# First attention of a two-layer block: where the inverse sums of the softmax are applied

## The chip, the cores and the metric

The kernel runs on one core of a Trainium2 chip. The metric is the device time of one execution in microseconds (us). Five engines work side by side, each in the order of its own queue, and wait for each other by semaphores: TensorE (PE in the profile, its weight loads PEld), VectorE (DVE), ScalarE (ACT), GpSimd (POOL), and SyncE (SP), which issues transfers. Matrix products land in eight PSUM banks of 128 partitions by 512 float32, called bank 0 to 7.

## The reference

Two transformer blocks follow one another on x of 512 rows by 1024 columns, all in float32: a gated FFN, a mixer, a gated FFN, and in the second block a mixer and an FFN. The change lies in the first mixer's attention, which has 8 heads of 64:

```python
s = jnp.einsum('bqhd,bkhd->bhqk', qb, kb).astype(jnp.float32) * scale + bias
valid = (c * CHUNK + kpos - pad) >= 0
s = jnp.where(valid[None, None], s, NEG_INF)
p = jax.nn.softmax(s, axis=-1)
return jnp.einsum('bhqk,bkhd->bqhd', p.astype(vb.dtype), vb)
```

Each chunk of 64 rows sees itself and the eight chunks before it, so at 512 rows all rows before it. Beside the attention the mixer pools the projection u over windows of 2, 4, 8 and 16 rows; both results go through the output product w_out.

## The kernel before

**Products.** The large products are split in three: each float32 operand is divided into a rounded part ("hi", made by ACT, L659 for weights) and a rest ("lo", made by DVE, L1206), and PE adds hi by hi, hi by lo and lo by hi (split3, L389, L392, L393).

**Units.** The attention stage goes through 16 units w: pair of heads p = w // 4, query tile q = w % 4 of 128 rows, and n = (q + 1) * 128 keys. A unit has two halves u = 2 * w + c, one for each head of the pair. Its steps, each with its engine and line:

- a_scores (PE, L2164): the scores of both heads into bank 4 and bank 5.
- a_min_of (DVE, L1392): adds the bias, keeps the result in a_s, and takes the row minimum (the scores carry a minus sign) into a_min.
- a_expo (ACT, L816): exp into a_p (three buffers in turn), the row sums into a_sum.
- a_turn (PE, L2216): transposes the blocks of a_p into bank 6 (even head) and bank 7 (odd head).
- a_turned_even (ACT, L825) and a_turned_odd (DVE, L1416): copy them to SBUF.
- a_weigh (PE, L2175; for the last pair a_weigh_cols, L2186): values times transposed probabilities, into bank p % 2, when all four units of the pair are turned.

**Normalization before.** The probabilities stay unnormalized up to here. Once a pair's four units are through exp, a_invert (DVE, L1400) takes the reciprocals of 8 columns of sums, a_spread_sums (PE, L2227) spreads them with 8 products over 64 partitions each into bank 2, a_spread_copy (ACT, L844) copies that to SBUF (a_bc, in the buffer sq_sum), and a_norm (DVE, L1408) multiplies the pair's bank with it into a_full (in the buffer sq). a_pair_hi (ACT, L848) and a_pair_lo (DVE, L1420) split a_full for the output product.

**Order.** All queues are written out by hand. In slot w, PE does the scores of w, a product of the pair before, the transposes of w - 1, and one or two steps (three matmuls each) of the projection u as filling, from the table fill = (2, 2, 2, 2, 2, 2, 2, 1, 1, 2, 2, 1, 1, 2, 0, 0); in slots 5, 9 and 13 it ends with a spreading block, and the last one stands behind the transposes of unit 15. DVE does in slot w the two minima of w, the odd copy of w - 1, and at times a tile of u (u_tile, L1429), a pool rest (pooled_lo, L1424) or a weight rest (L1206). ACT does the first exp of w, the even copy of w - 1, the second exp, and at times a hi part. POOL sums the pooling windows (L1888 to L1892) as soon as a tile of u is there. At the end come four pooling products with their scaled splits (ACT L870, DVE L1457), then the output product out1, whose first steps need these splits and whose last need those of the heads.

Of the kernel before, what the change touches and what calls it, by code (L numbers as in the profile page):

```python
# [24 lines left out]
P = 128  # L25
# [103 lines left out]
def build(nc, t):  # L129
    with ExitStack() as ctx:  # L130
# [67 lines left out]
        with ExitStack() as s:  # L198
# [6 lines left out]
            with ExitStack() as s2:  # L205
# [6 lines left out]
                a_full, a_bc = sq, sq_sum  # L212
# [289 lines left out]
        a_recip, a_spread, a_spread_out, a_normed = sem("sums_inverted"), sem("inverses_spread"), sem("inverses_copied"), sem("head_out_normed")  # L502
# [105 lines left out]
        def _(act):  # L608
# [231 lines left out]
            def a_spread_copy(p):  # L840
                act.wait_ge(a_spread, p + 1)
                if p >= 2:
                    act.wait_ge(a_normed, p - 1)
                act.copy(a_bc[:, p % 2, :], bank[2][:]).then_inc(a_spread_out, 1)  # L844

            def a_pair_hi(p):
                act.wait_ge(a_normed, p + 1)
                act.copy(part[1][:, p, :], a_full[:, p % 2, :]).then_inc(a_ohi, 1)  # L848

            for w in range(2 * HEADS):  # L850
# [7 lines left out]
                if w >= 5 and q == 1:  # L858
                    a_spread_copy(p - 1)
                if w == 10:  # L860
                    a_pair_hi(0)
# [11 lines left out]
            a_pair_hi(1)  # L873
            pool_out_hi(0)
            a_turned_even(2 * HEADS - 1)
            a_spread_copy(3)
# [309 lines left out]
        def _(dve):  # L1186
# [209 lines left out]
            def a_invert(p):  # L1396

                dve.wait_ge(a_exp, 8 * p + 8)
                by_head = lambda a: a[:, 8 * p:8 * p + 8].rearrange("p (q c) -> p c q", c=2)
                dve.reciprocal(a_rec[:, 8 * p:8 * p + 8].rearrange("p (c q) -> p c q", c=2), by_head(a_sum)).then_inc(a_recip, 1)  # L1400

            def a_norm(p):

                dve.wait_ge(a_weighed, 8 * p + 8)
                dve.wait_ge(a_spread_out, p + 1)
                if p >= 2:
                    dve.wait_ge(a_olo, p - 1)
                dve.tensor_tensor(a_full[:, p % 2, :], bank[p % 2][:], a_bc[:, p % 2, :], ALU.mult).then_inc(a_normed, 1)  # L1408
# [23 lines left out]
            for w in range(2 * HEADS):  # L1432
# [3 lines left out]
                if w >= 5 and q == 1:  # L1436
                    a_invert(p - 1)
# [8 lines left out]
                if w == 10:  # L1446
                    a_pair_lo(0)
# [12 lines left out]
            a_norm(2)  # L1460
            a_invert(3)
            pooled_lo(3)
            a_pair_lo(1)
# [5 lines left out]
            a_norm(3)  # L1469
# [465 lines left out]
        def _(pe):  # L1935
# [231 lines left out]
            def a_weigh(p, k):  # L2167

                if k == 0:
                    pe.wait_ge(a_thi, 4 * p + 4)  # L2170
                    pe.wait_ge(a_tlo, 4 * p + 4)
                    if p >= 2:
                        pe.wait_ge(a_normed, p - 1)
# [4 lines left out]
            def a_weigh_cols(p, q0, q1):  # L2178
# [3 lines left out]
                if q0 == 0:  # L2182
                    pe.wait_ge(a_normed, p - 1)
# [34 lines left out]

            def a_spread_sums(p):

                pe.wait_ge(a_recip, p + 1)
                if p >= 1:
                    pe.wait_ge(a_spread_out, p)
                for q in range(TT):
                    for c in range(2):
                        at = 8 * p + TT * c + q
                        mm = pe.matmul(bank[2][64 * c:64 * (c + 1), q * P:(q + 1) * P], a_rec[:, at:at + 1].broadcast_to([P, 64]),  # L2227
# [403 lines left out]
```

## Time and profile before

| | us |
|---|---|
| median of 3 runs (lowest, highest) | 1528.36 (1528.14, 1530.84) |
| the profiled execution | 1528.63 |
| its span in the trace | 1526.9 |
| PE busy | 1507.2 (99%) |
| DVE busy | 748.5 (49%) |
| ACT busy | 579.2 (38%) |
| POOL busy | 123.8 (8%) |

The profile is of one execution. Its span runs from the first to the last instruction; 1.7 us of the profiled time lie around it. The first attention fills the stretch from 459.5 to 521.3 us. A line number names the line of the kernel that issued an instruction. In the chain of waits each piece begins where the one before it ends, so that the pieces add up to the time that passed; on PE a piece runs from the end of the matmuls before to its own end. A half of a PE product on float32 operands may show as two matmuls, so that a spreading block of 8 products shows as 16.

### The profile page before, as it was taken

Reading aid. Unit: us, or ns where it says so; the run is one execution under the profiler, and the core shown is the slowest. Engines: PE = TensorE matmul, PEld = TensorE weight load, DVE = VectorE, ACT = ScalarE, POOL = GpSimd, SP = SyncE. Lnnn points to the kernel's source line nnn. Section 1 sums busy time; section 2 is a strip of 40 time slices with the busy share of each in tenths; the row PEclk is TensorE's granted clock in tenths of the full one; section 3 lists DMA queues with packets and bytes.
Section 4 is the critical chain, followed back from the end, with each engine's and each line's share of the span. In section 5 each row is a group of like instructions: output and inputs, shape, how many; then the busy total and the mean of one; then the engine's idle time right before and its main releaser. Section 6 shows DMA issues by size and latency. Waiting matters only on the chain.

```text
span 1526.9 us, 18908 instructions
## 1 busy us (share of the span) xinstructions
PE 1507.2 (99%) x6986; PEld 1233.7 (81%) x6986; DVE 748.5 (49%) x1070; ACT 579.2 (38%) x943; POOL 123.8 (8%) x102
## 2 busy tenths in 40 slices
PE   9999999999999999999999999999999999999998
PEld 7888888887886688888888888887788888888886
DVE  5444433347345654444323456776566542244434
ACT  5323221224325533323211356666745443124322
POOL 0000000002005120000000024255000000000000
PEclk9999999999999999999999999999999999999999
DMA  6333353334221233333333333620233332333332
GB/s 189 96 99 95 97 138 101 96 98 124 87 83 45 58 108 88 95 98 96 98 97 98 96 106 101 189 83 30 82 108 109 102 96 97 97 97 96 96 97 97
DMA packets 247833, 151.19 MB, mean 99 GB/s; under 512 B 18128, under 2 KB 230752, under 8 KB 247520
## 3 DMA queue, kind: packets, MB, share of 16 engines
q1 hardware_dynamic: 234432, 143.67, 31.9%
q10 hardware_dynamic: 13344, 6.75, 1.7%
q8 instruction: 36, 0.59, 0.2%
q14 instruction: 21, 0.17, 0.0%
HBM read 144.10 MB, written 5.78 MB: 98 GB/s over the span
## 4 chain that ended last, share of the span: by engine, by line
PE 92%; DVE 3%; ACT 2%; issue 1%; DMA 1%; SPq 0%; DVEq 0%; ACTq 0%
PE bank L389 29%; PE bank L393 28%; PE bank L392 28%; DVE w_low L1206 1%; PE bank L2164 1%; PE bank L2216 1%; DMA region_f<-in_x 1%; PE bank L2175 1%; PE bank L2395 0%; PE bank L2103 0%; PE bank L2248 0%; ACT w_high L659 0%; DMA rope_w<-rope_y 0%; PE bank L2227 0%; PE bank L1960 0%
## 5 line engine op out<-in xcount | busy, mean ns | idle before, releaser
L389 PE MATMUL bank<-region,w_high 128*128 128x512 f32 x1484 | 582.4, 392 | 4.5 <-DVE region L1260 1.4
L393 PE MATMUL bank<-region,w_low 128*128 128x512 f32 x1484 | 576.4, 388 | 0.0
L392 PE MATMUL bank<-region,w_high 128*128 128x512 f32 x1484 | 576.2, 388 | 0.0
L1206 DVE TENSOR_TENSOR w_low<-w_raw,w_high 128x1024 fp32r<-128x1024 f32 (+1 forms) x257 | 333.7, 1304 | 146.5 <-ACT w_high L659 142.4
L659 ACT CAST w_high<-w_raw 128x1024 fp32r<-128x1024 f32 (+1 forms) x259 | 265.5, 1027 | 261.2 <-DMA w_raw<-in_ffn_w_down 107.5
L389 PEld LDWEIGHTS bank<-region,w_high 128*128 128x128 f32 x1484 | 278.9, 188 | 64.7 <-DVE w_low L1206 3.1
L393 PEld LDWEIGHTS bank<-region,w_low 128*128 128x128 f32 x1484 | 278.7, 188 | 58.0
L392 PEld LDWEIGHTS bank<-region,w_high 128*128 128x128 f32 x1484 | 278.9, 188 | 55.3
L389 PE MATMUL bank<-w_high,region 128*128 128x512 f32 x416 | 164.3, 395 | 2.4 <-ACT x L986 1.5
L393 PE MATMUL bank<-w_high,region 128*128 128x512 f32 x416 | 162.2, 390 | 0.0
L392 PE MATMUL bank<-w_low,region 128*128 128x512 f32 x416 | 162.0, 389 | 0.0
L713 ACT CAST region<-ff_t 128x512 f32 (+1 forms) x76 | 47.3, 622 | 206.2 <-DVE ff_t L1251 202.5
L1248 DVE TENSOR_TENSOR ff_u<-bank,rstd 128x512 f32<-128x512 f32 x44 | 30.4, 692 | 152.0 <-PE bank L393 152.0
L389 PEld LDWEIGHTS bank<-w_high,region 128*128 128x128 f32 x416 | 78.1, 188 | 19.4 <-ACT x L986 2.4
L393 PEld LDWEIGHTS bank<-w_high,region 128*128 128x128 f32 x416 | 78.1, 188 | 16.6
L392 PEld LDWEIGHTS bank<-w_low,region 128*128 128x128 f32 x416 | 78.2, 188 | 15.5
L1245 DVE TENSOR_TENSOR ff_z<-bank,rstd 128x512 f32<-128x512 f32 x44 | 30.4, 691 | 98.6 <-PE bank L393 90.6
L1260 DVE TENSOR_TENSOR region<-ff_t,region 128x512 f32 (+1 forms) x76 | 52.3, 689 | 52.0 <-ACT region L713 52.0
L1281 DVE SCALAR_TENSOR_TENSOR x<-bank,x 128x512 f32<-128x512 f32 x24 | 16.6, 690 | 124.0 <-PE bank L393 123.9
L702 ACT ACTIVATE ff_s<-ff_z 128x512 f32<-128x512 f32 x44 | 27.8, 632 | 126.0 <-DVE ff_z L1245 126.0
L1868 POOL COPY sq_sum<-sq 128x512 f32<-128x512 f32 x4 | 2.5, 628 | 697.2 <-ACT sq L672 697.2
L711 ACT ACTIVATE ff_t<-ff_z 128x512 f32<-128x512 f32 x32 | 20.2, 632 | 98.1 <-DVE ff_z L1258 98.1
(273 smaller groups left out, 1203.5 us busy)
## 6 DMA issues: line engine op xcount, KB each, us to landing
w_raw<-in_ffn_w_down SPq DMA_DIRECT2D x48, 512.0 KB, 4.0
w_raw<-in_ffn_w_gate SPq DMA_DIRECT2D x44, 512.0 KB, 3.8
w_raw<-in_ffn_w_up SPq DMA_DIRECT2D x44, 512.0 KB, 3.8
w_raw<-in_w_in SPq DMA_DIRECT2D x40, 512.0 KB, 4.0
w_raw<-in_w_up SPq DMA_DIRECT2D x32, 512.0 KB, 4.0
w_raw<-in_w_down SPq DMA_DIRECT2D x32, 512.0 KB, 3.3
w_raw<-in_w_out SPq DMA_DIRECT2D x16, 512.0 KB, 3.9
region_f<-in_x SPq DMA_DIRECT2D x4, 512.0 KB, 7.3
```

What stands on the lines that cost most here:

```text
L389: mm = pe.matmul(out, a_hi, b_hi, start=start, stop=False)
L392: pe.matmul(out, a_hi, b_lo, start=False, stop=False)
L393: return pe.matmul(out, a_lo, b_hi, start=False, stop=stop)
L659: last = act.copy(piece(w_high[b % RING]), piece(w_raw[b % RING]))
L702: act.activation(ff_s[:, j % 2, :], ff_z[:, j % 2, :], ACT.Silu).then_inc(s_ready, 1)
L711: act.activation(ff_t[:, j % 2, :], ff_z[:, j % 2, :], ACT.Square).then_inc(t_ready, 1)
L713: act.copy(dst[:, bass.ds(idx, 1), :] if it is not None else dst[:, idx, :], ff_t[:, j % 2, :]).then_inc(hid_hi, 1)
L1206: last = dve.tensor_tensor(low, piece(w_raw[b % RING]), piece(w_high[b % RING]).bitcast(F32), ALU.subtract)
L1245: dve.tensor_tensor(ff_z[:, j % 2, :], bank[r % BANKS][:], rstd[:], ALU.mult).then_inc(z_ready, 1)
L1248: dve.tensor_tensor(ff_u[:, j % 2, :], bank[(r + 1) % BANKS][:], rstd[:], ALU.mult).then_inc(acc_free, 2)
L1260: dve.tensor_tensor(low_of(dst, place, idx, it), ff_t[:, j % 2, :], place.bitcast(F32), ALU.subtract).then_inc(hid_done, 1)
L1281: dve.scalar_tensor_tensor(x[:, n, :], acc[:], 0.5, x[:, n, :], ALU.mult, ALU.add).then_inc(acc_free, 1)
```

## The change

The probabilities are scaled before they are transposed: for each unit DVE takes the reciprocals of its two columns of sums as soon as both exps are done, waits for them, and multiplies both halves of a_p in place (a_norm(w), two TENSOR_SCALAR instructions of n columns). The transposes wait for these (semaphore a_normed) instead of for exp. The steps a_invert, a_spread_sums, a_spread_copy and the old a_norm fall away, with a_full and a_bc. The head outputs come out of the banks as they are: a_pair_hi and a_pair_lo read the bank, and PE waits for a_pair_lo instead of for the old a_norm before it uses that bank again. a_pair_hi moves from slot 10 to slots 9 and 13 on ACT, a_pair_lo to slots 10 and 14 on DVE. The core of the diff:

```diff
             def a_pair_hi(p):
-                act.wait_ge(a_normed, p + 1)
-                act.copy(part[1][:, p, :], a_full[:, p % 2, :]).then_inc(a_ohi, 1)
+
+                act.wait_ge(a_weighed, 8 * p + 8)
+                act.copy(part[1][:, p, :], bank[p % 2][:]).then_inc(a_ohi, 1)
...
-            def a_invert(p):
-
-                dve.wait_ge(a_exp, 8 * p + 8)
...
-            def a_norm(p):
-
-                dve.wait_ge(a_weighed, 8 * p + 8)
-                dve.wait_ge(a_spread_out, p + 1)
-                if p >= 2:
-                    dve.wait_ge(a_olo, p - 1)
-                dve.tensor_tensor(a_full[:, p % 2, :], bank[p % 2][:], a_bc[:, p % 2, :], ALU.mult).then_inc(a_normed, 1)
+            def a_norm(w):
+
+                n = (w % TT + 1) * P
+                dve.wait_ge(a_exp, 2 * w + 2)
+                link(dve.reciprocal(a_rec[:, 2 * w:2 * w + 2], a_sum[:, 2 * w:2 * w + 2]))
+                for u in (2 * w, 2 * w + 1):
+                    dve.tensor_scalar(a_p[:, u % 3, 0:n], a_p[:, u % 3, 0:n], a_rec[:, u:u + 1], None, ALU.mult).then_inc(a_normed, 1)
...
-                dve.tensor_tensor(part[1][:, 8 + p, :], a_full[:, p % 2, :], part[1][:, p, :].bitcast(F32), ALU.subtract).then_inc(a_olo, 1)
+                dve.tensor_tensor(part[1][:, 8 + p, :], bank[p % 2][:], part[1][:, p, :].bitcast(F32), ALU.subtract).then_inc(a_olo, 1)
...
                 if w >= 1:
                     a_turned_odd(w - 1)
+                a_norm(w)
                 if w == 8:
                     u_tile(2, bank[3])
-                if w >= 9 and q == 1:
-                    a_norm(p - 2)
-                if w == 10:
-                    a_pair_lo(0)
+                if w in (10, 14):
+                    a_pair_lo(p - 2)
...
-                    pe.wait_ge(a_exp, u + 1)
+                    pe.wait_ge(a_normed, u + 1)
...
-                if w >= 5 and q == 1:
-                    a_spread_sums(p - 1)
```

PE in slot 5, between the transposes of unit 4 (x2) and of unit 5 (x4); before:

```order
L2216 MATMUL bank<-const,a_p 128x128 x2
L389 MATMUL bank<-region,w_high 128x512
L392 MATMUL bank<-region,w_high 128x512
L393 MATMUL bank<-region,w_low 128x512
L389 MATMUL bank<-region,w_high 128x512
L392 MATMUL bank<-region,w_high 128x512
L393 MATMUL bank<-region,w_low 128x512
L2227 MATMUL bank<-const,a_rec 64x128 x8
L2164 MATMUL bank<-region_f 128x384 x2
L2175 MATMUL bank<-region_f 64x384 x2
L2216 MATMUL bank<-const,a_p 128x128 x4
```

and in the changed kernel (lines are numbered anew there: L2193 is a_turn, L2141 a_scores, L2152 a_weigh):

```order
L2193 MATMUL bank<-const,a_p 128x128 x2
L388 MATMUL bank<-region,w_high 128x512
L391 MATMUL bank<-region,w_high 128x512
L392 MATMUL bank<-region,w_low 128x512
L388 MATMUL bank<-region,w_high 128x512
L391 MATMUL bank<-region,w_high 128x512
L392 MATMUL bank<-region,w_low 128x512
L2141 MATMUL bank<-region_f 128x384 x2
L2152 MATMUL bank<-region_f 64x384 x2
L2193 MATMUL bank<-const,a_p 128x128 x4
```

The spreading block is gone, and everything else stands as it did. DVE from the second minimum of unit 10 to the first of unit 11; before:

```order
L1392 ISA a_s,a_min<-bank,bias 128x384
L1392 ISA a_min 128x1
L1416 COPY region_f<-bank 128x2x128
L1420 TENSOR_TENSOR region<-sq,region 128x512
L1392 ISA a_s,a_min<-bank,bias 128x512
```

and in the changed kernel (L1382 is a_min_of, L1400 a_turned_odd, L1390 and L1392 the new a_norm, L1404 a_pair_lo):

```order
L1382 ISA a_s,a_min<-bank,bias 128x384
L1382 ISA a_min 128x1
L1400 COPY region_f<-bank 128x2x128
L1390 RECIPROCAL a_rec<-a_sum 128x2
L1392 TENSOR_SCALAR a_p<-a_p,a_rec 128x384 x2
L1404 TENSOR_TENSOR region<-bank,region 128x512
L1382 ISA a_s,a_min<-bank,bias 128x512
```

Between the minima of one unit and those of the next stand now a reciprocal, which waits for ACT, and two scalings.

## Rows read from the trace of the kernel before

**Rows 1.** Page, part 1: busy us, share of the span, instructions of each engine
```profile
PE 1507.2 (99%) x6986; PEld 1233.7 (81%) x6986; DVE 748.5 (49%) x1070; ACT 579.2 (38%) x943; POOL 123.8 (8%) x102
```

**Rows 2.** Windows view, first attention: PE, PEld, DVE, ACT, POOL busy; PEclk; DMA; GB/s
```profile
459.50:521.30 61.80, 61.32 (x379) 37.06 (x378) 41.46 (x109) 38.98 (x102) 24.13 (x22) 1.00 0.15 41
```

**Rows 3.** Chain of waits, first attention: start us, us, what
```profile
469.27 0.80 PE bank L2216 x6
...
471.89 1.02 PE bank L2216 x8
...
483.99 0.80 PE bank L2216 x6
...
486.29 1.02 PE bank L2216 x8
...
491.41 1.02 PE bank L2227 x16
...
494.08 0.59 PE bank L2216 x4
...
508.36 1.06 PE bank L2164 x4
...
514.54 1.05 PE bank L2227 x16
```

**Rows 4.** Chain of waits, end of the same stage
```profile
515.61 0.59 ACT sq_sum L844
...
518.82 0.60 DVE sq L1408
```

**Rows 5.** Waits of PE's weight queue, 459 to 522: us, times, longest us
```profile
PEld bank L389 <- DVE region L1457: 0.5, 1, 0.5
```

**Rows 6.** Timeline of ACT, first attention: start us, us, operation, xcount
```profile
469.03 0.19 ACT L816 ACTIVATION_READ_ACCUMULATOR a_p<-a_s,a_min 128x1 f32 x1
...
485.26 0.72 ACT L816 ACTIVATE a_p<-a_s,a_min 128x512 f32<-128x512 f32 x1
...
485.88 0.19 ACT L816 ACTIVATION_READ_ACCUMULATOR a_p<-a_s,a_min 128x1 f32 x1
...
492.29 0.19 ACT L816 ACTIVATION_READ_ACCUMULATOR a_p<-a_s,a_min 128x1 f32 x1
...
505.81 0.19 ACT L816 ACTIVATION_READ_ACCUMULATOR a_p<-a_s,a_min 128x1 f32 x1
```

**Rows 7.** Timeline of DVE, first attention; in brackets idle time ahead and what ended it
```profile
483.44 0.69 DVE L1392 CUSTOM_DVE_ANT_0 a_s<-bank,bias 128x512 f32<-128x512 f32 x1 [1.55 <-PE bank L2164]
...
507.01 0.56 DVE L1392 CUSTOM_DVE_ANT_0 a_s<-bank,bias 128x384 f32<-128x384 f32 x1 [0.56 <-PE bank L2164]
...
507.97 0.09 DVE L1392 DVE_READ_ACCUMULATOR2_ANT a_min<- 128x1 f32 x1
```

**Rows 8.** Groups of DVE by line and form: count, busy us, mean ns
```profile
L1258 DVE TENSOR_SCALAR ff_z<-bank 128x512 f32<-128x512 f32 x32 | 22.1, 691 | 32.7 <-PE bank L393 32.7
...
L1366 DVE CAST head_rows<-const 128x512 fp32r<-128x512 f32 x1 | 0.4, 426 | 0.0
...
L1487 DVE CAST max_rows<-const 128x512 fp32r<-128x512 f32 x1 | 0.4, 412 | 0.0
```

**Rows 9.** Timelines of DVE and POOL, second attention
```profile
1007.39 0.16 DVE L1599 RECIPROCAL d_rec<-d_sum 128x1 f32<-128x1 f32 x1
...
1007.59 0.22 DVE L1600 SCALAR_TENSOR_TENSOR d_lam<-d_sum,neg_lam,d_rec 128x1 f32<-128x1 f32 x1
...
1020.11 0.88 DVE L1600 SCALAR_TENSOR_TENSOR d_lam<-d_sum,neg_lam,d_rec 128x1 f32<-128x1 f32 x1
...
1019.89 1.08 POOL L1924 TENSOR_TENSOR c_acc<-c_acc,x 128x509 f32<-128x509 f32 x1
```

**Rows 10.** Line L2216, weight loads of the transposes: ns min/median/max
```profile
L2216 PEld LDWEIGHTS bank<-const,a_p x80: 138/140/143, 463.0 to 514.2; 128*128 128x128 f32 x80
```

More of the change, by code:

```diff
@@ L211, in build @@
                 a_rec = sb("a_rec", [P, 4 * HEADS], F32, s2)
-                a_full, a_bc = sq, sq_sum
         with ExitStack() as s:
@@ L501, in build @@
             "turned_lo", "values_weighed", "head_out_hi", "head_out_lo"))
-        a_recip, a_spread, a_spread_out, a_normed = sem("sums_inverted"), sem("inverses_spread"), sem("inverses_copied"), sem("head_out_normed")
+        a_normed = sem("probs_normed")
         far_copied = sem("far_copied")
@@ L838, in pooled_hi @@
                 act.copy(part[1][:, 4 + j, :], u_pad[:, 3 - j, PAD:]).then_inc(pd_hi, 1)
-            def a_spread_copy(p):
-                act.wait_ge(a_spread, p + 1)
-                if p >= 2:
-                    act.wait_ge(a_normed, p - 1)
-                act.copy(a_bc[:, p % 2, :], bank[2][:]).then_inc(a_spread_out, 1)
             def a_pair_hi(p):
-                act.wait_ge(a_normed, p + 1)
-                act.copy(part[1][:, p, :], a_full[:, p % 2, :]).then_inc(a_ohi, 1)
+                act.wait_ge(a_weighed, 8 * p + 8)
+                act.copy(part[1][:, p, :], bank[p % 2][:]).then_inc(a_ohi, 1)
             for w in range(2 * HEADS):
@@ L857, in _ @@
                     bias_load(2 * p + q + 1)
-                if w >= 5 and q == 1:
-                    a_spread_copy(p - 1)
-                if w == 10:
-                    a_pair_hi(0)
+                if w in (9, 13):
+                    a_pair_hi(p - 2)
                 if w in (5, 8, 12):
@@ L872, in _ @@
             pooled_hi(3)
-            a_pair_hi(1)
             pool_out_hi(0)
             a_turned_even(2 * HEADS - 1)
-            a_spread_copy(3)
             a_pair_hi(2)
@@ L1435, in _ @@
                     u_tile(w // 5 + 1, bank[3])
-                if w >= 5 and q == 1:
-                    a_invert(p - 1)
                 a_min_of(2 * w)
@@ L1458, in pool_out_lo @@
                                          ALU.mult, ALU.subtract).then_inc(acc_free, 1)
-            a_norm(2)
-            a_invert(3)
             pooled_lo(3)
-            a_pair_lo(1)
             a_turned_odd(2 * HEADS - 1)
@@ L1468, in _ @@
             pool_out_lo(2)
-            a_norm(3)
             split_lo(BLK["poolw"] + AHEAD)
@@ L2172, in a_weigh @@
                     if p >= 2:
-                        pe.wait_ge(a_normed, p - 1)
+                        pe.wait_ge(a_olo, p - 1)
                 for c in range(2):
@@ L2182, in a_weigh_cols @@
                 if q0 == 0:
-                    pe.wait_ge(a_normed, p - 1)
+                    pe.wait_ge(a_olo, p - 1)
                 for k in range(q1):
@@ L2217, in a_turn @@
                     mm.then_inc(a_turned, 1)
[L2219 to L2227, printed above, removed]
-                                       CI(C_IDENT), start=True, stop=True)
-                mm.then_inc(a_spread, 1)
             def d_turn(w):
@@ L2264, in _ @@
                 side_steps("u", DT + sum(fill[:w]), DT + sum(fill[:w + 1]), x_in1)
-                if w >= 5 and q == 1:
-                    a_spread_sums(p - 1)
             a_weigh(2, TT - 1)
@@ L2270, in _ @@
             a_turn(2 * HEADS - 1)
-            a_spread_sums(3)
             pool_product(1)
@@ L2277, in mixed_in @@
                 if k == 7:
-                    pe.wait_ge(a_normed, 3)
+                    pe.wait_ge(a_olo, 3)
                 if k >= 4:
```

4 lines of the change are left out of this document (removed).

## The prediction

> **What bounds the kernel now.** I read the busy line of the page first: PE works 99% of the span, DVE 49%, ACT 38% [rows 1]. So work taken off PE is worth its full time, and time in which PE waits costs its full time, while work on DVE and ACT is free until PE waits for it. Next comes the stretch of the first attention alone: in its 61.8 us PE is busy 61.32, DVE 41.46, ACT 38.98, POOL 24.13, at a granted clock of 1.00 [rows 2]. PE hardly pauses there either. The third view is the chain of waits through it: it runs on PE from the first scores to 515.6 us, and every spreading block (L2227) stands on it with its whole length [rows 3]. Only behind the last spreading block does it leave PE, go through the ACT copy L844 and the DVE product L1408 [rows 4], and come back to PE when a DVE rest (L1457) is done; PE's weight queue waited 0.5 us for that one [rows 5].
>
> I number the units of the stage w = 0 to 15, as the loop does: pair of heads w // 4, query tile w % 4, so 128, 256, 384 or 512 keys, two heads each. The ring of a unit is: scores (PE), bias and minimum (DVE), exp (ACT), transposes (PE), copies (ACT for the even head, DVE for the odd one).
>
> **What the change removes.** Four spreading blocks, all on the chain: 1.02 us each for the first three (they are alike, one is shown) and 1.05 for the last [rows 3], 4.1 us in all. At the end of the stage the copy L844 and the product L1408 go, both on the chain there with 0.59 and 0.60 us [rows 4]; they end behind a PE that would be 1.05 earlier, so I expect the 0.5 us wait [rows 5] to go too. Its bounds are 0 and 0.5; I take 0.5, since more was removed on that detour than the wait is long. The whole gain is 4.6 us. The head outputs are then rounded from the bank instead of from SBUF: same count, same size, off the path, so nothing.
>
> **What it adds.** On DVE, for each of 16 units, a reciprocal of two columns, a wait for it, and two in-place scalings of the probabilities; the transposes now wait for the scalings instead of for exp. Four reciprocals and four 512-column products leave DVE.
>
> The reciprocal's wait for the second exp blocks DVE's queue: behind it stand the minima of the next unit (for which ACT waits), and every few units a weight rest, a pool tile or a u_pad tile. PE's waits for a bank (for the rest of the pair before last instead of for the product) fall on a step at least two units old, so I cost them at nothing: the work between covers them.
>
> Price of a scaling: no row shows a TENSOR_SCALAR from SBUF to SBUF on 128 partitions. Nearest is the one-source CAST from SBUF to SBUF, 128x512, 0.41 to 0.43 us; the same TENSOR_SCALAR from a bank takes 0.69 [rows 8]. These are my bounds. I take a value near the cast, because source and place are its own, with a little for the per-partition scalar: 0.47 for 512 columns, 0.40, 0.31 and 0.24 for 384, 256 and 128 (estimates, scaled from the cast with a fixed part of 0.15 to 0.2). The Trainium skill, "VectorE: DVE Perf Modes", section "Mode 2×_2P — use both read ports for one tensor", says the same of the kind: one-source fp32 operations reach two elements per cycle when both sides are in SBUF and not with a bank. The pair of cast and bank row agrees (0.43 against 0.69).
>
> Price of the hand-overs: a reciprocal with its wait takes 0.20 us from its start to the next start (1007.39 to 1007.59, the same pattern in the second attention) [rows 9]; exp's end to DVE about 0.04 (an estimate from the 0.02 to 0.04 "issue" pieces between engines, as between 515.59 and 515.61 in [rows 3, 4]); and a transpose that was waited for shows its weight load, 0.14 [rows 10], with another 0.04 ahead of it. So for a 512-column unit exp's end to the first transpose costs 0.04 + 0.20 + 0.47 + 0.18 = 0.89 us that was zero before; 0.82, 0.73 and 0.66 for the smaller ones.
>
> **Where this fits and where not.** Unit 2: its last exp reads its sum out at 469.03 and ends at 469.22 [rows 6], and PE starts its transposes at 469.27 [rows 3]. There is no slack, so 0.8 us of stall.
>
> Units 3, 7 and 11 have 512 columns and the least PE work ahead of them. From the start of DVE's first minimum (483.44 [rows 7]) the ring runs through the first exp and the even copy to the second exp (485.26), whose sum is read out from 485.88 for 0.19 [rows 6]: 2.63 us, and with the new 0.89 it is 3.52. PE needs from the transposes of unit 6 to those of unit 7 483.99 to 486.29, that is 2.30 us, and as much from 10 to 11, a round later; from 2 to 3 it is 2.62 [rows 3]. Where does the minimum start? DVE runs in order, and the minimum of unit 7 now stands behind both scalings of unit 6. If unit 6's transposes are released just in time by the first scaling, the second ends 0.14 us later than their start, and the stall of unit 7 is 3.52 + 0.14 - 2.30 = 1.36. If DVE is ahead, the minimum starts 0.55 before them, as now (483.44 against 483.99), and the stall is 0.67. Since the removed block makes PE arrive 1.02 us earlier in each round of four units, I lean to the upper end: 1.2 us each for units 7 and 11. For unit 3, where PE has one product step more, the upper end is 1.04; I take 0.9, since unit 2 is itself just released.
>
> The last round: unit 13's second exp reads out at 505.81 and ends at 506.00 [rows 6]. Reciprocal and two scalings of 256 columns then end at about 506.8, the projection tile u_pad follows (0.6, as the 512-column product L1408 [rows 4]), and the minimum of unit 14 starts at 507.3 instead of 507.01, where DVE had idled 0.56 [rows 7]. In PE's time, 1.02 earlier now, it is 1.3 late. The scores of unit 15 need both minima of unit 14; these ended at 508.06 [rows 7] and the scores began at 508.36 [rows 3], so 0.3 of it is covered and 1.0 is stall. Behind it unit 14's transposes wait another 0.25, by the ring of 384 columns, and the product that needs the odd copy of unit 14 waits 0.75, since two scalings, a rest (L1420, now ahead of unit 15) and two 512-column minima stand in front of that copy on DVE. Together 2.0 us (the 0.25 and 0.75 are estimates from the rows of the rings above).
>
> Of the other units 9 is the tightest: its exp ends at 492.48 [rows 6], its transposes start at 494.08 [rows 3], and without the block between them 0.58 us are left for 0.73. The rest have more. I count nothing for them. Sum of the stalls by the rings: 0.8 + 0.9 + 1.2 + 1.2 + 2.0 = 6.1 us.
>
> **POOL beside it.** POOL works 24.13 of the 61.8 us [rows 2]. In the second attention a DVE product of one column with two SBUF sources takes 0.22 us alone and 0.88 where a POOL addition runs (DVE from 1020.11, POOL 1019.89 to 1020.97) [rows 9]: DVE waited it out. The scalings have one tensor source, and no row shows one against POOL; bounds are nothing, and 0.66 for each one caught. Some four tenths of the 32 are issued while POOL works, but a second one right behind the first passes, and the delay counts only in units without slack. I take two to three such waits, 1.6 us. The Trainium skill, "SBUF — State Buffer", section "Who interferes with whom", speaks against the change here: a DVE operation in a two-port mode, tensor_scalar among them, and any GpSimd operation lock each other out for the whole instruction. By that rule the delays would be at the upper bound, the third case below; by no lock at all the sum would be 1.6 lower.
>
> **Sum.** -4.6 + 6.1 + 1.6 = +3.1 us. The profiled execution took 1528.63 (span 1526.9 and 1.7 around it), so 1531.7; the median of the runs shown lies 0.27 lower, so **1531.5**, rounded. Behind the stage PE is the bound again, so nothing gives the time back.
>
> **Rivals.**
> 1. Time near 1527.0, not slower. The rings overlap better than I have them: DVE stays ahead of PE as it does now (it idles 20 of the 61.8 us), so that units 7 and 11 pay the lower 0.67 each and unit 3 0.5 (about half its upper end), unit 2 pays 0.8, the last round 0.6, POOL nothing: 3.2 against 4.6, -1.4 us. It decides if the minimum of a 512-column unit still starts before the transposes of the unit ahead of it. For it: DVE's idle time. Against it: that idle time lies behind waits for PE, and PE comes earlier now.
> 2. About 1534.9: the scalings run at the bank's rate, 0.69 for 512 columns. Then each 512-column ring is longer by 0.22, its minimum starts later by 0.16, and the last round pays it twice: some 0.4 to 0.5 in each of seven places, +3.4 over the forecast. Against it: the casts of [rows 8].
> 3. About 1533.6: each scaling caught waits out a POOL instruction of 1.0 to 1.5 us, and reaches PE in units 1, 2, 9, 10 and 14. At half an instruction, some 0.65, in three places more than taken, +2.0.
>
> **How the numbers follow.** The forecast with its own range of 1530.0 to 1533.0 has 0.46; rival 1 0.24, rival 2 0.08, rival 3 0.22. A measurement of this kernel can tell about 0.2%, 3.06 us, so the line to slower is 1531.42. The forecast lies across it: 0.24 above, 0.22 below. With rivals 2 and 3 slower is 0.53 (0.01 of rival 3 stays below the line); of rival 1, 0.07 would gain more than 0.2% (stalls under 1.5 us). Same is 0.40. The range that leaves out 2 in 10 reaches from inside rival 1 to beyond the third: 1528.4 to 1535.6.
>
> **What would show it.** L2227 is gone from PE (64 matmuls, 4.1 us). The scalings' mean in the by-form view: 0.43 to 0.5 for 512 columns confirms, 0.69 is rival 2, and single ones over 1 us in POOL's time are rival 3. PE's weight queue waits for the scalings ahead of the transposes of units 2, 3, 7 and 11 by about a microsecond each, and for the minima ahead of the scores of unit 15; if these waits sum to under 4 us, rival 1 is right. The wait for L1457 is gone. The prediction is wrong if the stage is not some 3 us longer than its 61.8 us, or if time moves outside it.

## The result, and the profile after

| | before, us | after, us |
|---|---|---|
| median (lowest, highest; 12 runs each) | 1528.32 (1527.96, 1530.89) | 1533.07 (1532.72, 1535.59) |
| the profiled execution | 1528.63 | 1532.83 |
| first scores on PE to out1's first addition on DVE | 65.49 | 69.85 |

The changed kernel is slower: the ratio of the times is 1.0031 with a 95% interval of 1.0023 to 1.0039, a loss of 4.7 us. Forecast were 1531.5, a loss of 3.1 us, and a range of 1528.4 to 1535.6. The third line of the table I call the **stage length** from here on. It runs from the start of the first a_scores on PE (459.54 before, 459.62 after) to the first addition of x to a bank of out1 on DVE (525.03 and 529.47), so it holds all that the change touches. The four rows, of the kernel before

```profile
459.54 0.48 PE L2164 MATMUL bank<-region_f 64*128 64x128 f32 x2
525.03 0.69 DVE L1475 TENSOR_TENSOR x<-bank,x 128x512 f32<-128x512 f32 x1 [3.22 <-PE bank L393]
```

and of the changed one:

```profile
459.62 0.48 PE L2141 MATMUL bank<-region_f 64*128 64x128 f32 x2
529.47 0.69 DVE L1452 TENSOR_TENSOR x<-bank,x 128x512 f32<-128x512 f32 x1 [3.20 <-PE bank L392]
```

The stage grew by 4.36 us, and the whole span by 4.1 (1526.9 to 1531.0): the loss lies in the stage. A stage length comes from one profiled execution; that of e_nopool (below) took 2.1 us more than its median, but at a granted clock of 1.00 in the stage, so of it only the stage is used.

In the changed kernel a_min_of is L1382, the new a_norm L1390 (reciprocal) and L1392 (scaling), a_turned_odd L1400, the split's rest L1196, a_expo L815, a_turned_even L824, a_scores L2141, the value products L2152 (last pair L2163), a_turn L2193. The busy line of the page, beside [rows 1]:

```profile
PE 1503.6 (98%) x6922; PEld 1230.1 (80%) x6922; DVE 759.0 (50%) x1110; ACT 577.9 (38%) x939; POOL 124.3 (8%) x102
```

and the window of the stage, the same 61.8 us as in [rows 2] (PE, PEld, DVE, ACT, POOL busy, granted clock):

```profile
459.50:521.30 61.80, 54.78 (x284) 31.40 (x284) 47.73 (x143) 32.16 (x92) 24.69 (x22) 1.00 0.14 38
```

PE has 64 matmuls less and is busy 3.6 us less, yet the kernel takes longer: in the stage PE fell from 61.32 to 54.78 busy us at the same clock of 1.00. An engine that was full now waits. Whom for, says the timeline of PE in the changed kernel (start us, us, what; in brackets the idle time ahead and what ended it). These are all its rows with such idle time in the stage, but for 0.37 us ahead of the second product, which the kernel before has too:

```profile
467.91 1.60 PE L2141 MATMUL bank<-region_f 64*128 64x512 f32 x4 [0.17 <-DVE a_min L1382]
470.18 0.88 PE L2193 MATMUL bank<-const,a_p 128*128 128x128 f32 x6 [0.66 <-DVE a_p L1392]
473.76 1.09 PE L2193 MATMUL bank<-const,a_p 128*128 128x128 f32 x8 [0.89 <-DVE a_p L1392]
482.48 0.70 PE L2193 MATMUL bank<-const,a_p 128*128 128x128 f32 x4 [0.78 <-DVE a_p L1392]
489.67 1.09 PE L2193 MATMUL bank<-const,a_p 128*128 128x128 f32 x8 [1.17 <-DVE a_p L1392]
495.37 1.25 PE L2141 MATMUL bank<-region_f 64*128 64x384 f32 x4 [0.51 <-DVE a_min L1382]
504.43 1.09 PE L2193 MATMUL bank<-const,a_p 128*128 128x128 f32 x8 [1.09 <-DVE a_p L1392]
512.69 1.60 PE L2141 MATMUL bank<-region_f 64*128 64x512 f32 x4 [0.57 <-DVE a_min L1382]
518.04 1.52 PE L2163 MATMUL bank<-region_f 128*64 128x384 f32 x12 [0.58 <-ACT region_f L824]
```

The rows are the transposes of units 2, 3, 5, 7 and 11, the scores of units 3, 10 and 15, and the value products of the last pair. Their idle time sums to 6.4 us. Waits within a row lie beside it: the six transposes of unit 14 (not shown) take 1.23 where the six of unit 2 take 0.88, and the scores of unit 15 take 1.60 where they took 1.13 before. That the second half of those transposes waits for the second scaling follows from the order, and no row shows it.

The groups by form on DVE (count, busy us, mean ns, idle time ahead):

```profile
L1392 DVE TENSOR_SCALAR a_p<-a_p,a_rec 128x512 f32<-128x512 f32 x8 | 3.5, 483 | 0.1
L1392 DVE TENSOR_SCALAR a_p<-a_p,a_rec 128x384 f32<-128x384 f32 x8 | 3.3, 460 | 0.1
L1390 DVE RECIPROCAL a_rec<-a_sum 128x2 f32<-128x2 f32 x16 | 2.7, 166 | 11.4 <-ACT a_p L815 11.4
```

A scaling of 512 columns takes 0.48 us; the forecast had 0.47. And the last column holds what the forecast did not add up: DVE stands idle 11.4 us ahead of the 16 reciprocals, 0.7 per unit, waiting for the second exp.

### The profile page after: what moved, and what is told of

Its sections match the earlier page's. It is cut to its first block, busy times and chain, and to the rows that moved or that the text cites. A ratio compares the mean times of both kernels' runs of the same rounds, so it can differ in the third digit from the quotient of the medians.

```text
span 1531.0 us, 18807 instructions
## 1 busy us (share of the span) xinstructions
PE 1503.6 (98%) x6922; PEld 1230.1 (80%) x6922; DVE 759.0 (50%) x1110; ACT 577.9 (38%) x939; POOL 124.3 (8%) x102
## 4 chain that ended last, share of the span: by engine, by line
PE 91%; ACT 3%; DVE 3%; issue 2%; DMA 1%; SPq 0%; DVEq 0%; ACTq 0%
PE bank L388 29%; PE bank L391 29%; PE bank L392 29%; DVE w_low L1196 1%; DMA region_f<-in_x 1%; ACT w_high L658 1%; ACT a_p L815 0%; PE bank L2193 0%; PE bank L2357 0%; PE bank L2080 0%; PE bank L2141 0%; PE bank L2213 0%; PE bank L2152 0%; PE bank L1937 0%; DVE a_p L1392 0%
## 5 line engine op out<-in xcount | busy, mean ns | idle before, releaser
L1196 DVE TENSOR_TENSOR w_low<-w_raw,w_high 128x1024 fp32r<-128x1024 f32 (+1 forms) x257 | 334.0, 1305 | 144.7 <-ACT w_high L658 140.6
```

Of the source, the lines that this page charges most:

```text
L1196: last = dve.tensor_tensor(low, piece(w_raw[b % RING]), piece(w_high[b % RING]).bitcast(F32), ALU.subtract)
```

## The experiments

Eleven kernels ran beside the kernel before, whose median was 1528.3 to 1528.5 in all of them.

| run | median, us (runs) | ratio to before [95%] | stage length, us |
|---|---|---|---|
| before | 1528.32 (12) | | 65.49 |
| after | 1533.07 (12) | 1.0031 [1.0023, 1.0039] | 69.85 |
| e_gain | 1524.42 (10) | 0.9976 [0.9966, 0.9986] | 61.01 |
| e_both | 1535.84 (4) | 1.0047 [1.0031, 1.0064] | 72.61 |
| e_short | 1528.64 (10) | 1.0004 [0.9994, 1.0014] | 65.36 |
| e_half | 1529.16 (10) | 1.0004 [0.9994, 1.0013] | 66.03 |
| e_nopool | 1530.16 (10) | 1.0007 [0.9998, 1.0017] | 66.87 |
| b_nopool | 1528.42 (10) | 1.0000 [0.9990, 1.0010] | 65.36 |
| e_fill | 1533.26 (6) | 1.0032 [1.0019, 1.0044] | 69.83 |
| e_thin | 1532.58 (7) | 1.0028 [1.0017, 1.0040] | 69.40 |
| b_thin | 1524.98 (11) | 0.9978 [0.9969, 0.9987] | 61.63 |
| e_lag | 1528.59 (10) | 1.0005 [0.9995, 1.0014] | 65.11 |
| e_lag2 | 1528.18 (11) | 0.9995 [0.9986, 1.0004] | 64.85 |

### The gain alone, and the loss alone

e_gain is the changed kernel without the reciprocals and scalings:

```diff
-                a_norm(w)
...
-                    pe.wait_ge(a_normed, u + 1)
+                    pe.wait_ge(a_exp, u + 1)
```

> The changed kernel with the reciprocals and the scalings left out and the transposes waiting for exp again (the softmax is not normalized at all). What is removed stays removed, nothing is added: this is the gain alone. Theory (all four spreading blocks and the 0.5 us wait at the end of the stage are on the path): 4.6 us under the kernel before, 1523.7. Rival (a part of the removed time was covered, and other waits come up behind it): 1525.5 or more.

It gained 3.9 us by the medians (0.7 less than expected, but under the rival's 1525.5) and 4.5 by the stage length (65.49 - 61.01); the forecast's gain was 4.6. PE then waits nowhere in the stage but for the 0.37 us that were there before. So the whole loss is the reciprocals and scalings: 69.85 - 61.01 = 8.8 us by the stage length, 8.7 by the medians, where the forecast had 6.1 + 1.6 = 7.7.

e_both is the kernel before with the reciprocals and scalings put in (a second array of inverses, so that the spreading still works), the spreading blocks kept:

```diff
+            def a_scale(w):
+                n = (w % TT + 1) * P
+                dve.wait_ge(a_exp, 2 * w + 2)
+                link(dve.reciprocal(a_inv[:, 2 * w:2 * w + 2], a_sum[:, 2 * w:2 * w + 2]))
+                for u in (2 * w, 2 * w + 1):
+                    dve.tensor_scalar(a_p[:, u % 3, 0:n], a_p[:, u % 3, 0:n], a_inv[:, u:u + 1], None, ALU.mult).then_inc(a_scaled, 1)
...
-                    pe.wait_ge(a_exp, u + 1)
+                    pe.wait_ge(a_scaled, u + 1)
```

> The kernel before, spreading kept, with the reciprocals and scalings added and the transposes waiting for them (the result is divided by the sums twice). This is the loss alone. Theory (rings that PE does not cover; the spreading blocks give cover back in units 5, 9 and 13 only): 7 to 9 us over the kernel before, 1535.3 to 1537.3, with PE waiting about a microsecond ahead of the transposes of units 2, 3, 7 and 11. Rival (the loss arises because PE arrives earlier without the spreading blocks): 4 us or less over before, 1532.3.

The loss alone, on the kernel before, is 7.1 us by the stage length and 7.5 by the medians, as expected. The two halves don't add up quite: with the scalings in place, the removal of the spreading blocks saves only 72.61 - 69.85 = 2.8 us instead of 4.5. Some of PE's removed work was no longer on the path. That was the first sign that PE had stopped setting the pace.

### What of it is the scalings' length

e_short keeps every reciprocal, wait and scaling, but a scaling handles only two columns, so that most probabilities stay unscaled:

```diff
             def a_norm(w):
-                n = (w % TT + 1) * P
+                n = 2
```

> The changed kernel with each scaling cut to 2 columns (the rest of the probabilities stays unnormalized); reciprocals, waits, order and count of instructions are the same. It tells the length of the scalings from the hand-overs. Theory: a 512-column ring gets shorter by 0.35 us and the minimum behind it starts 0.3 earlier, so the waits of units 3, 7, 11 fall by some 0.6 each, units 2 and 5 and the last round by 0.3 each: 1529.5 to 1530.5. Rival one (the length of the scalings is all of it): 1524.5. Rival two (only the extra waits between engines count): 1532.5 or more.

It took 1528.64, that is 4.4 us less than the changed kernel and 4.2 more than e_gain. The time is 0.9 below the expected range, so the length of the scalings counts for more than I had thought, but it is far from the 1524.5 of the first rival: half of the loss is the scalings' length (with what POOL adds to it), and the other half comes with the hand-over alone: the wait for both exps, the reciprocal, and the order on DVE.

e_half leaves the arithmetic whole, and lets each half have its own reciprocal as soon as its own exp is done:

```diff
-                dve.wait_ge(a_exp, 2 * w + 2)
-                link(dve.reciprocal(a_rec[:, 2 * w:2 * w + 2], a_sum[:, 2 * w:2 * w + 2]))
                 for u in (2 * w, 2 * w + 1):
+                    dve.wait_ge(a_exp, u + 1)
+                    link(dve.reciprocal(a_rec[:, u:u + 1], a_sum[:, u:u + 1]))
```

> The changed kernel with a reciprocal of its own for each half of a unit, so that the first half is scaled as soon as its own exp is done, and the transposes of the even head no longer wait for the second exp. Same result as the reference, one reciprocal with its wait (0.2 us) more per unit. Theory (the ring from the second exp to the first transpose is the loss): most of the waits ahead of the transposes go, 1528 to 1530. Rival (DVE's queue, in which the minima of the next unit stand behind the wait for exp, is the loss): 1532 or more, since the queue only gets longer.

It has 16 reciprocals more and is 3.9 us faster than the changed kernel, as expected, since the first scaling now runs while ACT does the second exp. So more busy time on DVE need not cost time: 3.9 of the 8.7 us are the position of the first scaling behind the second exp. The other 4.7 us stay, and by e_short the length of the scalings counts too.

### POOL

e_nopool is the changed kernel, and b_nopool the kernel before, with POOL's additions over the windows replaced by one instruction of one column:

```diff
-                for k in range(g + 1):
-                    dst = win[:, k % 2, :]
-                    link(pool.tensor_tensor(dst[:, PAD:], src[:, PAD:], src[:, PAD - 2 ** k:PAD - 2 ** k + S], ALU.add))
-                    src = dst
...
+                pool.tensor_scalar(u_pad[:, g, PAD:PAD + 1], u_pad[:, g, PAD:PAD + 1], 0.5, None, ALU.mult).then_inc(pool_done, 1)
```

> The changed kernel with POOL's work in this stage cut to one column per tile (the pooling windows are not summed), so that nothing runs on POOL beside the scalings. Theory (the rings are the main loss, POOL adds 1.3 to 1.6 us of it: the wait of 0.78 ahead of the transposes of unit 5, the one of 0.51 ahead of the scores of unit 10, a little in the last round): 1531.4 to 1531.8. Rival (DVE waiting out POOL is the main loss): 1529.5 or less.

> The kernel before with the same cut of POOL's work, as the base of the run beside it. Theory: PE is the bound and DVE has idle time, so within 0.5 us of the kernel before, 1528.3; only the 0.5 us wait for DVE's minima ahead of the scores of unit 3 could change. Rival (DVE waiting for POOL already counts in the kernel before): 1527.3 or less.

In the kernel before POOL costs nothing that can be seen (ratio 1.0000, stage length 65.36 against 65.49). In the changed kernel it costs 2.9 us by the medians and 3.0 by the stage length, about twice the 1.3 to 1.6 expected, though less than the rival's 3.6. The rows that differ on DVE, the changed kernel first:

```profile
465.90 1.48 DVE L1196 TENSOR_TENSOR w_low<-w_raw,w_high 128x1024 fp32r<-128x1024 f32 x1
477.27 1.98 DVE L1196 TENSOR_TENSOR w_low<-w_raw,w_high 128x1024 fp32r<-128x1024 f32 x1
481.12 1.57 DVE L1392 TENSOR_SCALAR a_p<-a_p,a_rec 128x256 f32<-128x256 f32 x2
493.44 1.53 DVE L1196 TENSOR_TENSOR w_low<-w_raw,w_high 128x512 fp32r<-128x512 f32 x1
514.48 1.10 DVE L1392 TENSOR_SCALAR a_p<-a_p,a_rec 128x384 f32<-128x384 f32 x2
```

and the same five without POOL's work (e_nopool):

```profile
465.78 1.23 DVE L1196 TENSOR_TENSOR w_low<-w_raw,w_high 128x1024 fp32r<-128x1024 f32 x1
476.89 1.23 DVE L1196 TENSOR_TENSOR w_low<-w_raw,w_high 128x1024 fp32r<-128x1024 f32 x1 [0.25 <-ACT w_high L658]
479.98 0.61 DVE L1392 TENSOR_SCALAR a_p<-a_p,a_rec 128x256 f32<-128x256 f32 x2
491.50 0.68 DVE L1196 TENSOR_TENSOR w_low<-w_raw,w_high 128x512 fp32r<-128x512 f32 x1
511.69 0.75 DVE L1392 TENSOR_SCALAR a_p<-a_p,a_rec 128x384 f32<-128x384 f32 x2
```

Read the starts as a running account of how far the changed kernel is behind the one without POOL: 0.12 at the first, 0.38 at the second, 1.14 at the third, 1.94 at the fourth and 2.79 at the last, whose own 0.35 makes 3.1. The first 0.12 is only where the stage starts (459.62 against 459.50), so 3.0 is left, which is the difference of the stage lengths. Almost nothing is regained: 0.16, between the third row and the fourth. The rests of weights (L1196) bring 0.25 + 0.75 + 0.85 = 1.85 us of it, the scalings the other 1.2. These rests were about as long in the kernel before (1.32, 1.92 and 1.53), where it cost nothing. The row of the kernel before that answers to the fourth, and that of b_nopool:

```profile
489.25 1.53 DVE L1206 TENSOR_TENSOR w_low<-w_raw,w_high 128x512 fp32r<-128x512 f32 x1
```

```profile
489.18 0.68 DVE L1206 TENSOR_TENSOR w_low<-w_raw,w_high 128x512 fp32r<-128x512 f32 x1
```

Two other scalings were also caught (unit 0 with 0.88 for two instead of 0.48, unit 4 with 0.73 instead of 0.48) but moved nothing behind them: DVE would have waited for PE or ACT there. The Trainium skill, "SBUF — State Buffer", section "Who interferes with whom", names both kinds: tensor_scalar in its two-port mode, and DVE instructions with two SBUF inputs beside a GpSimd instruction that reads SBUF. The rows agree with both, but for the pair of unit 9 that the last section names.

### Is it cover that PE lacks, or a loop that PE isn't in?

The forecast had PE arrive at the transposes of units 7 and 11 with too little work ahead. e_fill moves filling steps of u there from other slots:

```diff
-            fill = (2, 2, 2, 2, 2, 2, 2, 1, 1, 2, 2, 1, 1, 2, 0, 0)
+            fill = (2, 2, 2, 2, 0, 2, 2, 3, 1, 2, 0, 3, 1, 2, 0, 0)
```

> The changed kernel with the filling steps dealt out otherwise: slot 4 gives two to slot 7 and slot 10 gives two to slot 11, so that 1.4 us more of PE work lies ahead of the transposes of units 7 and 11, and none is added or removed. Same result as the reference. Theory (the loss is cover that PE lacks in front of the 512-column units): the waits of 1.17 and 1.09 us there go and nothing as large comes in their place: 1530.5 to 1531.2. Rival (DVE is the bound of the round, and the wait only moves to another unit): 1532.5 or more.

The waits named did shrink, that of unit 7 from 1.17 to nothing and that of unit 11 from 1.09 to 0.45. But the time didn't: 1533.26, stage 69.83 against 69.85. Another came up where the filling had been taken from (the scores of unit 5, 0.60, ahead of what is left at unit 11); on PE in e_fill:

```profile
479.40 1.25 PE L2141 MATMUL bank<-region_f 64*128 64x384 f32 x4 [0.60 <-DVE a_min L1382]
...
504.18 1.09 PE L2193 MATMUL bank<-const,a_p 128*128 128x128 f32 x8 [0.45 <-DVE a_p L1392]
```

This is the rival's time (1532.5 or more). So cover was not what was missing, and my picture of single stalls fell. The new theory is a **closed loop** that holds once per unit. DVE runs in order, so the minima of unit w + 1 stand behind the scalings of unit w, these behind the reciprocal, this behind the second exp, and the exps behind the minima of unit w. Only the transposes of PE lie in it (the copies to SBUF wait for them), not the filling. The chain of waits of the changed kernel shows a piece of it, around unit 7:

```profile
487.10 0.51 issue
487.63 0.18 ACT a_p L815
487.81 0.36 ACT region_f L824
488.18 0.72 ACT a_p L815 x2
488.92 0.18 DVE a_rec L1390
489.12 0.50 DVE a_p L1392
...
489.67 1.09 PE bank L2193 x8
```

The link from a scaling to the minimum of the next unit stands in the same chain from unit 2 to unit 3:

```profile
470.04 0.41 DVE a_p L1392
470.45 0.60 DVE a_s L1382
```

In the kernel before the chain through this stage stays on PE [rows 3]. Here it goes through the first exp, the even copy, the second exp, the reciprocal and the scaling, one behind the other, before PE gets to its transposes.

e_thin tests the loop: each of the 24 filling steps in the stage issues two matmuls instead of three. b_thin does the same to the kernel before.

```diff
-            return pe.matmul(out, a_lo, b_hi, start=False, stop=stop)
...
+        def split2(pe, out, a_hi, a_lo, b_hi, b_lo, start, stop, new_block=False):
+            mm = pe.matmul(out, a_hi, b_hi, start=start, stop=False)
+            if new_block:
+                mm.then_inc(w_used, 1)
+            return pe.matmul(out, a_lo, b_hi, start=False, stop=stop)
...
-                    mm = split3(pe, bank[out][:], hi[:, k, :], lo[:, k, :], x_hi, x_lo, k == 0, k == DT - 1, k == 0)
+                    thin = name == "u" and out == 3
+                    mm = (split2 if thin else split3)(pe, bank[out][:], hi[:, k, :], lo[:, k, :], x_hi, x_lo, k == 0, k == DT - 1, k == 0)
```

> The changed kernel with PE's filling made thinner: each of the 24 filling steps of the projection u in the stage issues two matmuls instead of three (the product of hi by lo is left out, so u is less exact). That takes 24 x 0.233 = 5.6 us of work off PE (0.23 from one filling matmul to the next at 483.25 to 483.48) and touches nothing on DVE, ACT or POOL. Theory of the closed loop (per unit: minima, exp, reciprocal behind the second exp, scalings, and the next minima behind these on DVE): between unit 2 and unit 14 DVE and ACT set the pace, so the work taken from the 17 steps there turns into waits of PE, and only the 7 steps ahead of and behind them give time back: about -1.6 against the changed kernel, stage near 68.2 us. Rival, the prediction's picture (stalls at units 2, 3, 7 and 11 alone, the others with slack): only the 7 steps right ahead of these turn into waits, -4.0, stage near 65.9. Second rival, stalls of fixed size whatever PE does: -5.6, stage near 64.2.

> The kernel before with the same thinner filling (two of three matmuls in the 24 filling steps of u), as the base for the run with the changed kernel. PE bounds this stage now at 61.32 of 61.8 us, so most of the 5.6 us must come back: -5.6 if no ring is near, -4.0 if the units that had no slack (2, 3, 7, 11) then wait. Both theories of the changed kernel say the same here; if it falls by under 2 us, the loop of DVE and ACT was as tight before the change as behind it, and the closed loop is no effect of the change.

With 5.6 us of work off PE, the kernel before became 3.6 us faster (3.9 by the stage length; near the expected 4.0), and the changed kernel 0.5 (0.45 by the stage length), less even than the 1.6 that I had left for the loop. The work taken off turned into waits (PE in e_thin: us, times, longest; L2201 are the transposes, L2149 the scores):

```profile
PE bank L2201 <- DVE a_p L1399: 5.7, 6, 1.4
PE bank L2149 <- DVE a_min L1389: 3.2, 5, 1.1
```

In the changed kernel these two were:

```profile
PE bank L2193 <- DVE a_p L1392: 4.6, 5, 1.2
PE bank L2141 <- DVE a_min L1382: 1.3, 3, 0.6
```

The waits in such rows grew by 3.0 us; the other 2 of the 5.1 that did not come back don't show as waits ahead of rows. And DVE kept its pace. The scalings of units 7 and 11 in the changed kernel:

```profile
489.12 0.88 DVE L1392 TENSOR_SCALAR a_p<-a_p,a_rec 128x512 f32<-128x512 f32 x2
503.89 0.88 DVE L1392 TENSOR_SCALAR a_p<-a_p,a_rec 128x512 f32<-128x512 f32 x2
```

and in e_thin:

```profile
488.85 0.88 DVE L1399 TENSOR_SCALAR a_p<-a_p,a_rec 128x512 f32<-128x512 f32 x2
503.61 0.88 DVE L1399 TENSOR_SCALAR a_p<-a_p,a_rec 128x512 f32<-128x512 f32 x2
```

A round of four units takes 14.77 us in the one and 14.76 in the other, with a third of the filling gone. Before the change, PE's transposes of units 7 and 11 stood 13.70 us apart (486.29 [rows 3] and 499.99 in the chain of waits), with PE busy in between. Who waits for whom has turned round. The minima on DVE, in the lines view of the kernel before and of the changed kernel (the last column is the idle time ahead of them and what ended it):

```profile
L1392 DVE CUSTOM_DVE_ANT_0 a_s<-bank,bias 128x128 f32<-128x128 f32 (+3 forms) x32 | 14.5, 482 | 7.6 <-PE bank L2164 7.5
```

```profile
L1382 DVE CUSTOM_DVE_ANT_0 a_s<-bank,bias 128x128 f32<-128x128 f32 (+3 forms) x32 | 14.4, 483 | 0.6 <-PE bank L2141 0.6
```

Before, DVE waited 7.5 us for PE's scores. After, only units 0 and 1 still wait for them (0.37 and 0.28 us), from then on the scores are there, and PE waits for DVE.

### Opening the loop

If the loop is the cause, the change must become harmless when the scalings of a unit stand behind the minima of the next one. e_lag does that: transposes one slot later, six buffers for the probabilities instead of three (the freed sq and sq_sum), and on DVE the scaling of unit w - 1 behind the minima of unit w. The reciprocal then finds its sums ready. The run was planned with e_fill, still under the picture of missing cover, and it changes two things at once: the order on DVE, and a whole slot more of PE's work ahead of the transposes. That cover alone is not the remedy was shown by e_fill.

```diff
                 a_min_of(2 * w)
                 a_min_of(2 * w + 1)
                 if w >= 1:
-                    a_turned_odd(w - 1)
-                a_norm(w)
+                    a_norm(w - 1)
+                if w >= 2:
+                    a_turned_odd(w - 2)
...
-                if w >= 1:
-                    a_turn(w - 1)
+                if w >= 2:
+                    a_turn(w - 2)
```

> The changed kernel with the transposes one slot later (unit w - 2 in slot w) and the scaling of unit w - 1 behind the minima of unit w, with six buffers for the probabilities instead of three (the two tiles that the change set free serve as the others); products and head roundings move one slot later with them. Same result as the reference, same instructions. Theory (the loss is only the length of the ring against PE's cover; a whole slot of cover hides it, POOL's share too): the gain alone stays, 1524.0 to 1525.5. Rival one (DVE has too much work in the stage, in whatever order): 1530 or more. Rival two (the end of the stage, where all transposes are late, gives it back): 1527 to 1529.

It took 1528.59, 4.5 us less than the changed kernel with all the same arithmetic on DVE, but 4.2 more than e_gain: the expected 1524.0 to 1525.5 was missed. The time is that of the second rival, but by the rows only about 1.1 of the 2.8 us that PE still waited lie at the end of the stage. Left were, among others, three waits of 0.3 to 0.4 us of the value products; two of them end with the odd copy, which stood behind the scalings on DVE (the third is given no releaser). e_lag2 puts the odd copy ahead of them:

```diff
-                if w >= 1:
-                    a_norm(w - 1)
                 if w >= 2:
                     a_turned_odd(w - 2)
+                if w >= 1:
+                    a_norm(w - 1)
```

> The changed kernel with transposes one slot later and six buffers for the probabilities, as in the run before with that lag, but with the odd copy of unit w-2 ahead of the scalings of unit w-1 on DVE, since that copy waits for nothing that DVE still has to do. Theory of the closed loop: the three waits of 0.38, 0.38 and 0.33 of the value products (which waited for the odd copy behind the scalings) and the two or three of 0.2 go; left are the 0.44 at unit 3 and POOL's 0.6 at unit 14. So about 1.3 us under the run with the lag alone (1528.6), near 1527.2, which is faster than the kernel before by about 0.07%, and 6 us under the changed kernel. Rival: the minima and scalings come later by the copy's 0.3 to 0.5 us and the scores or transposes wait instead: 1528.3 to 1529.

Those waits went, but the time fell by only 0.4 us to 1528.18, not by 1.3: the rival was nearer, and the intervals of the two runs overlap. PE in e_lag2 waits in other places (L2150 scores, L2202 transposes):

```profile
PE bank L2150 <- DVE a_min L1388: 1.2, 3, 0.5
PE bank L2202 <- DVE sq L1398: 0.6, 1, 0.6
```

and DVE no longer waits at the reciprocal:

```profile
L1396 DVE RECIPROCAL a_rec<-a_sum 128x2 f32<-128x2 f32 x16 | 2.5, 154 | 0.0
```

With 0.0 where 11.4 stood the loop is open. What is left ahead of the scores is DVE's own queue in bursts, as ahead of the scores of unit 10, where a rest beside POOL (1.53) and two tiles stand ahead of the minima. The ratio to the kernel before, 0.9995 with 0.9986 to 1.0004, can't be told from no change; no version here beats the kernel before by more than a measurement shows and still computes the whole.

## Why the prediction was right, and where it was not

**Direction and range: right.** Slower was the likeliest side, and 1533.07 lies in the range, 1.6 us above the forecast and 0.5 below the third rival's 1533.6.

**The gain: right, or a little too large.** 4.6 forecast, 4.5 by the stage length of e_gain and 3.9 by its median; the wait of [rows 5] shrank to 0.2, where it was to go.

**The price of a scaling: right.** 0.48 for 512 columns; without POOL's work 0.42, 0.35 and 0.28 for the others (e_nopool), against estimates of 0.47, 0.40, 0.31 and 0.24. The second rival needed 0.69 and is out.

**The stalls by the rings: the sum was right, the reason only half.** Forecast 6.1; e_nopool less e_gain is 5.9 by the stage length (66.87 - 61.01), 5.7 by the medians. The single places look as good: units 2, 3, 7 and 11 wait 0.66, 0.89, 1.17 and 1.09, where 0.8, 0.9, 1.2 and 1.2 stood. So the first rival's 3.2 us is out, and in the changed kernel its condition with it: the minimum of unit 7 starts behind the first transposes of unit 6, no longer 0.55 ahead (rows of PE's and DVE's timelines).

```profile
486.13 0.87 PE L2193 MATMUL bank<-const,a_p 128*128 128x128 f32 x6
...
486.27 0.68 DVE L1382 CUSTOM_DVE_ANT_0 a_s<-bank,bias 128x512 f32<-128x512 f32 x1
...
489.92 0.28 DVE L1382 CUSTOM_DVE_ANT_0 a_s<-bank,bias 128x128 f32<-128x128 f32 x1
```

But for unit 7 that is luck. In e_nopool, where the 5.9 was measured, this minimum still starts 0.36 us ahead of those transposes,

```profile
484.33 0.68 DVE L1382 CUSTOM_DVE_ANT_0 a_s<-bank,bias 128x512 f32<-128x512 f32 x1
...
484.69 0.87 PE L2187 MATMUL bank<-const,a_p 128*128 128x128 f32 x6
```

and unit 7 waits 0.67, the first rival's figure to the digit; it reaches 1.17 only with POOL's delays. The sum came out because more than forecast was lost elsewhere: by the starts of PE's rows in e_nopool and e_gain, 1.2 us at unit 3 (0.9 forecast) and 2.2 in the last round (2.0). And I took these as four places where PE lacked work, with slack in between. By e_fill and e_thin they are where one loop of DVE and ACT comes to light that paces the units from unit 2 on: move PE's work, and the waits move with it. The upper end of my ring, 3.52 + 0.14 us from one unit to the next, was that loop (the minima of units 7 and 8 start 3.65 us apart in the rows above); I used it for one unit at a time.

The last round was 2.0 in the forecast. The scores of unit 15 wait 0.57 ahead of their row and 0.47 within it (1.0 forecast), and the value products 0.58 (0.75), the latter not for the odd copy as I had it but for the even one on ACT (518.04); the transposes of unit 14 are 0.35 longer only with POOL's work.

**POOL: the step that failed.** 1.6 was taken, 2.9 to 3.0 was measured, and this term is most of the miss of 1.6 us. I counted only scalings caught beside POOL, and for them I was near (1.2 measured). I missed 1.85 us through instructions that the change doesn't touch: the rests of weights, already long beside POOL in the kernel before, where DVE's idle time took that up. The prediction named them as standing behind the blocked reciprocal, and then costed only the reciprocal's delay to them, not theirs to the loop. In a closed loop a delay on DVE counts in nearly every unit that it falls in: of the 3.8 us of delays beside POOL, 3.0 came through. The third rival had the time nearly right by a mechanism of which only the smaller part came: 0.65 per scaling caught in three more places.

**What stays open.** The loop's length is not derived instruction by instruction here. Why e_lag2 doesn't come nearer to e_gain (64.85 against 61.01 by the stage length) is only partly told by its rows: 1.8 us are waits ahead of PE's rows; that the other 2 lie within grouped rows (four score matmuls take 1.60 us there and 1.13 in e_gain) is argued and not summed up. In e_lag2 POOL still delays DVE (the two scalings of unit 3 take 1.67 us at 473.35, 0.88 without a delay), and no run takes POOL's work from it, so how much of the rest is POOL's is open too. So is what the loop is worth by itself, since e_lag gives PE more cover as well.

## What to carry to other kernels

Before work is put on an engine with idle time, look at what that idle time is: if it is waiting for the bound engine, it is spare only as long as the new work doesn't wait for a later step of the same ring, since an in-order queue then closes a loop and that loop, not the busy sums, sets the pace. Put an instruction that waits for another engine's result behind the work of the next item, not ahead of it; here that, with the transposes a slot later and three more buffers, was worth 4.5 us, about as much as the change cost. Whether an engine still sets the pace is shown by taking work off it: the same 5.6 us off PE gave 3.6 before the change and 0.5 behind it.

## What was not expected of the hardware

The scaling with one SBUF source waits out POOL's instructions: two of 256 columns from 481.12 on took 1.57 us beside a POOL instruction from 481.00 to 482.27, and 0.61 without. It does not always do so: in unit 9 such a pair took 0.62, though by the timeline a POOL instruction ran from 496.25 to 497.92 and the pair started at 496.83. What tells the two apart I did not test. A subtraction of 128x512 with two SBUF sources took 1.53 beside POOL and 0.68 without. The minima, with one source in a bank and one in SBUF, took a mean of 483 ns with POOL's work and 485 without: POOL did not touch them.
